# The scans of a hybrid recurrent layer: where the next chunk's level matrices, the read-outs and the second attention stand in the order of work

**Trace summary.** The page is one execution under the profiler, slowest core; times in us unless marked ns, Lnnn a source line. Parts: engine busy times, 40 slices in busy tenths (PEclk is TensorE's granted clock), DMA queues, the critical chain, the costliest instruction groups (busy, mean ns, idle before and its releaser), DMA issues. The chain is left out here.

```text
span 3506.5 us, 90832 instructions
## 1 busy us (share of the span) xinstructions
PE 3151.4 (90%) x37105; PEld 2875.5 (82%) x37105; DVE 2283.7 (65%) x4484; ACT 1617.0 (46%) x2917; POOL 873.0 (25%) x1232
## 2 busy tenths in 40 slices
PE   7899989999689999999959981799999999999996
PEld 3887867777489889999947760699999999999996
DVE  4575549995478778778867768455555555555555
ACT  2313756665445445444446540344444444444454
POOL 0110000000066666666622200111121111111213
PEclk8999999999799999999979985799999999999998
DMA  5465336665644554444356632565566555655685
GB/s 177 126 182 172 85 99 197 201 201 156 179 109 103 130 135 102 107 106 98 79 155 193 179 105 96 170 194 181 182 200 203 188 189 185 193 181 184 205 291 186
DMA packets 583428, 561.43 MB, mean 160 GB/s; under 512 B 211550, under 2 KB 527262, under 8 KB 582138
## 3 DMA queue, kind: packets, MB, share of 16 engines
q1 hardware_dynamic: 547084, 447.27, 42.7%
q0 software_dynamic: 36016, 109.52, 10.6%
HBM read 418.33 MB, written 138.33 MB: 159 GB/s over the span
## 5 line engine op out<-in xcount | busy, mean ns | idle before, releaser
L3431 DVE TENSOR_TENSOR exp_wlo<-exp_raw,exp_whi 128x2048 fp32r<-128x2048 f32 x192 | 440.0, 2293 | 364.1 <-ACT exp_whi L3332 356.5
L3332 ACT CAST exp_whi<-exp_raw 128x2048 fp32r<-128x2048 f32 x189 | 360.1, 1905 | 75.0 <-DMA exp_raw<-in_w_up 73.5
L1030 PE MATMUL mix_acc<-proj_hThi,mix_wlo 128*128 128x448 f32 (+3 forms) x920 | 357.8, 389 | 14.5 <-DVE mix_wlo L1398 14.5
L1030 PE MATMUL mix_acc<-proj_hTlo,mix_whi 128*128 128x448 f32 (+3 forms) x920 | 335.9, 365 | 0.0
L1030 PE MATMUL mix_acc<-proj_hThi,mix_whi 128*128 128x448 f32 (+3 forms) x920 | 335.7, 365 | 0.0
L3261 PE MATMUL moe_o<-moe_hidhi,exp_wlo 128*128 128x272 f32 x1024 | 308.3, 301 | 2.6 <-DVE moe_hidlo L3545 2.6
L3261 PE MATMUL moe_g<-moe_xThi,exp_wlo 128*128 128x272 f32 x1024 | 300.4, 293 | 1.0 <-DVE moe_xTlo L3435 1.0
L3261 PE MATMUL moe_o<-moe_hidhi,exp_whi 128*128 128x272 f32 x1024 | 298.4, 291 | 0.0
L3261 PE MATMUL moe_g<-moe_xThi,exp_whi 128*128 128x272 f32 x1024 | 297.6, 291 | 0.0
L3261 PE MATMUL moe_u<-moe_xThi,exp_wlo 128*128 128x272 f32 x1024 | 297.1, 290 | 0.0
L3261 PE MATMUL moe_u<-moe_xThi,exp_whi 128*128 128x272 f32 x1024 | 296.9, 290 | 0.0
(11 more groups left out here) (391 smaller groups left out, 8557.9 us busy)
## 6 DMA issues: line engine op xcount, KB each, us to landing
exp_raw<-in_w_gate SPq DMA_DIRECT2D x64, 1024.0 KB, 5.1
exp_raw<-in_w_up SPq DMA_DIRECT2D x64, 1024.0 KB, 5.1
exp_raw<-in_w_down SPq DMA_DIRECT2D x64, 1024.0 KB, 5.1
scn_plain<-rec SPq DMA_DIRECT2D x68, 384.0 KB, 3.6
rec<-mix_arena SPq DMA_DIRECT2D x24, 896.0 KB, 4.3
proj<-mix_out POOLq DMA_DIRECT2D x88, 224.0 KB, 2.5
scn_grc<-grec SPq DMA_DIRECT2D x136, 128.0 KB, 3.7
mix_arena<-in_w_ada SPq DMA_DIRECT2D x12, 1024.0 KB, 6.3
```

Of the source, the lines that this page charges most:

```text
L1030: mm = pe.matmul(acc[n % ACCS][0:width, 0:tn], wt[:, k, 0:width], hT[hp][:, k, t0:t0 + tn], start=k == 0 and i == 0, stop=k == KD - 1 and ...
L3332: act.copy(w[k % RING][0][:, :, :], raw[k % RAW][:, :, :]).then_inc(hi_done[k % RING], 1)
L3431: dve.tensor_tensor(w[k % RING][1][:, :, :], raw[k % RAW][:, :, :], w[k % RING][0][:, :, :], ALU.subtract).then_inc(lo_done[k % RING], 1)
```

**Old kernel.**

| what | value |
| --- | --- |
| time, median of 3 (lowest to highest) | 3511.6 us (3509.75 to 3511.67) |
| the profiled execution's own time | 3508.28 us |
| its span in the profile | 3506.5 us |
| PE / PEld (weight load) / DVE / ACT / POOL busy share of the span | 90% / 82% / 65% / 46% / 25% |
| mean granted TensorE clock | 0.951 of full speed |
| products of the scans' levels (scn_U, scn_Ys), first and last start | 972.7 to 1767.3 us |

**Reference program.**

```python
def step(S, inp):                       # RWKV-7, per token and head
    r_t, w_t, kk_t, a_t, v_t, k_t = inp
    sa = jnp.einsum('dbhij,dbhj->dbhi', S, -kk_t)
    S = S * w_t[..., None, :] + sa[..., None] * (kk_t * a_t)[..., None, :] + v_t[..., None] * k_t[..., None, :]
    return S, jnp.einsum('dbhij,dbhj->dbhi', S, r_t)
...
def step(S, inp):                       # GLA, per chunk of 64 tokens
    qc, kc, vc, lac = inp
    b = jnp.cumsum(lac, axis=2)
    diff = b[:, :, :, None] - b[:, :, None, :]
    dec = jnp.exp(jnp.where(mask, diff, -jnp.inf))
    att = jnp.einsum('dbthk,dbshk,dbtshk->dbhts', qc, kc, dec)
    o = jnp.einsum('dbhts,dbshv->dbthv', att, vc) + jnp.einsum('dbthk,dbhkv->dbthv', qc * jnp.exp(b), S)
    bl = b[:, :, -1]
    S = S * jnp.exp(bl)[..., None] + jnp.einsum('dbshk,dbshv->dbhkv', kc * jnp.exp(bl[:, :, None] - b), vc)
    return S, o
```

**Patch.** TensorE now does the next chunk's `strict` right after `joined(1)` and not after `keys_by_token`. `grown(1)` stands ahead of both `read_out`s, not between them. The attention of group 1 is split: levels 0 to 3 ahead of `grown(4)`, the rest behind it. `grown(5)` stands ahead of `old_state_out(0)`. VectorE's masking of the level matrices, its `pairs` and `attention_masked(0)` move ahead likewise. `pairs` reads the identity from a copy in PSUM, made once.

```diff
--- before.py
+++ after.py
@@ -1781,12 +1781,14 @@
         pL = [bank[7][:, HW * g:HW * (g + 1)] for g in range(G)]
         g1, g2 = [bank[4], bank[6]], [bank[5], bank[7]]
         pOld = [g1[g][:, HW:2 * HW] for g in range(G)]
+        eye_ps = bank[7][:, G * HW:G * HW + C]
 
         def each(name):
             return [st.sem(f"{name}_{g}") for g in range(G)]
 
         def rings(name):
             return [st.sem(f"{name}_{u}") for u in range(NB)]
+        eye_there = st.sem("eye_there")
         con_in, rec_in, grec_in = st.sem("con_in"), rings("rec_in"), rings("grec_in")
         lm_done, u0_done, t0_done, kr_done, rk_done, bk_done = (each(n) for n in (
             "lm_done", "u0_done", "t0_done", "kr_done", "rk_done", "bk_done"))
@@ -2033,6 +2035,7 @@
             def _(pe):
                 pe.wait_ge(con_in, 48)
                 pe.wait_ge(state0, 3 * G)
+                pe.wait_ge(eye_there, 1)
 
                 def heads(out, lhsT, rhs, start=True, stop=True):
 
@@ -2169,15 +2172,17 @@
                             mm = heads(cols(pKT[g], j, C), kh[g][:, j, :], eye)
                     mm.then_inc(kT_mm, 1)
 
-                def attention(g, c):
+                def attention(g, c, levels):
                     u = c % NB
-                    for e in (bk_done if g == 0 else kT_done):
-                        pe.wait_ge(e, c + 1)
-                    if g:
-                        pe.wait_ge(lm_done[1], min(c + 2, NCH))
-                    pe.wait_ge(kf_done[g], c + 1)
-                    pe.wait_ge(qf_done[g], c + 1)
-                    for l in range(NA):
+                    if levels.start == 0:
+                        for e in (bk_done if g == 0 else kT_done):
+                            pe.wait_ge(e, c + 1)
+                        pe.wait_ge(kf_done[g], c + 1)
+                        pe.wait_ge(qf_done[g], c + 1)
+                    if g and levels.stop == NA:
+                        for e in u0_done:
+                            pe.wait_ge(e, min(c + 2, NCH))
+                    for l in levels:
                         for j in range(GN):
                             out = cols(g1[g] if l < CA else g2[g], l % CA * GN + j, C)
                             if l < LEVELS:
@@ -2226,27 +2231,28 @@
                     joined(c, 1)
                     if c in (NCH_CTX - 1, NCH_CTX):
                         states_turned(c)
+                    if c + 1 < NCH:
+                        strict(c + 1)
                     values_seen(c)
+                    grown(c, 1)
                     read_out(0, c)
-                    grown(c, 1)
                     read_out(1, c)
                     joined(c, 2)
                     state_seen(c)
                     grown(c, 2)
                     keys_by_token(c)
-                    if c + 1 < NCH:
-                        strict(c + 1)
                     joined(c, 3)
                     keys_turned(c)
                     grown(c, 3)
-                    attention(0, c)
+                    attention(0, c, range(NA))
                     joined(c, 4)
+                    attention(1, c, range(CA))
                     grown(c, 4)
-                    attention(1, c)
+                    attention(1, c, range(CA, NA))
                     joined(c, 5)
                     gla_added(0, c)
+                    grown(c, 5)
                     old_state_out(0, c)
-                    grown(c, 5)
                     corrected(0, c)
                     corrected(1, c)
                     gla_output(0, c)
@@ -2268,6 +2274,8 @@
                     for seg in range(2):
                         dve.memset(gSs[seg][g][:, :, :], 0.0).then_inc(state0, 1)
                 dve.wait_ge(con_in, 48)
+                dve.tensor_copy(eye_ps, eye).then_inc(eye_there, 1)
+                dve.wait_ge(eye_there, 1)
 
                 def strict(g, c):
 
@@ -2278,7 +2286,7 @@
                 def pairs(g, c):
                     u, t = Ui[c % 2][g], Ti[c % 2][g]
                     dve.wait_ge(lm_done[g], c + 1)
-                    dve.tensor_tensor(u[:, :, :], LM[c % 2][g][:, :, 0, :], eye.unsqueeze(1).to_broadcast([P, UN, C]), ALU.add).then_inc(u0_done[g], 1)
+                    dve.tensor_tensor(u[:, :, :], LM[c % 2][g][:, :, 0, :], eye_ps.unsqueeze(1).to_broadcast([P, UN, C]), ALU.add).then_inc(u0_done[g], 1)
                     dve.wait_ge(u0_done[g], c + 1)
                     dve.transpose(t[:, :, :].rearrange("p j t -> p (j t)"), u[:, :, :].rearrange("p j t -> p (j t)")).then_inc(t0_done[g], 1)
 
@@ -2364,25 +2372,26 @@
                     joined(c, 1)
                     if c in (NCH_CTX - 1, NCH_CTX):
                         states_turned(c)
+                    if more:
+                        strict(0, c + 1)
                     values_seen(0, c)
                     values_seen(1, c)
                     turned(c, 1)
                     read_out(0, c)
                     read_out(1, c)
                     joined(c, 2)
+                    if more:
+                        strict(1, c + 1)
                     turned(c, 2)
+                    if more:
+                        pairs(0, c + 1)
                     joined(c, 3)
                     if more:
-                        strict(0, c + 1)
+                        pairs(1, c + 1)
                     turned(c, 3)
-                    if more:
-                        strict(1, c + 1)
-                        pairs(0, c + 1)
                     joined(c, 4)
+                    attention_masked(0, c)
                     turned(c, 4)
-                    if more:
-                        pairs(1, c + 1)
-                    attention_masked(0, c)
                     joined(c, 5)
                     attention_summed(0, c)
                     attention_masked(1, c)
```

**Effect.** Faster: a run takes 1.2% less time than it did.

The changed kernel took 3468.05 us (median of 4 runs, 3465.03 to 3469.34) against 3511.64 us (3509.75 to 3513.39): ratio 0.9875, 95% interval 0.986 to 0.9891, a gain of 44 us. Taken again in a later group of runs it took 3481.82 us against 3516.99 us, ratio 0.990 (0.9884 to 0.9917), a gain of 35 us. Kernels of one group are compared with the kernel before of that group; between groups only the ratios are.

What follows compares the result with a forecast made beforehand. The prediction took TensorE to bound the scans: 0.9 us a chunk won less 0.4 given back leaves 0.5, times 33 or 34 chunks about 17 us, hence 3494 us, with a range of 3476 to 3512 us.

Steps and rivals of the forecast that it cites:

- TensorE bounds the scans, and only its idle time can be won.: Scans: TensorE's matmuls are busy 95.47 us in 100; the change only reorders its work, so only idle time is winnable.
- The waits at level 4 and ahead of the corrected products, 0.9 us a chunk.: TensorE's weight loads idle 0.7 us a chunk behind Ys, 0.4 before corrected products; of up to 1.1, 0.9 counted as won.
- 0.4 us a chunk comes back at joined(3) and grown(3).: VectorE's earlier second level mask delays the level-2 turn; joined(3) waits 0.1 to 0.4 us, grown(3) a little; 0.4 counted lost.
- The identity in PSUM changes next to nothing.: VectorE's pairs additions, reading the identity from PSUM: next to no effect claimed, as they aren't on TensorE's path.
- The sum: Scans: 0.9 us a chunk won less 0.4 given back, times 33 or 34 chunks, about 17 us.
- the net, 0.5 us a chunk: Scans: gain claimed per chunk, 0.9 us won from the two waits less 0.4 us given back.

**Why the prediction was too cautious.**

The main cause of the faster kernel: in the scans TensorE no longer waits for VectorE and ScalarE. From 1000 to 1720 us its matmuls had waited 16.5 us for VectorE's Ys and 2.4 us for ScalarE's U, and now wait for neither; all that is left but 0.5 us is put down to "issue". The two steps with these waits, joined(4) and grown(5), took 1.02 us less a chunk on average, and the head of the chunk (joined(1) up to the read-outs) 0.35 us less; a step's time runs from its first weight load to that of the next step. A chunk takes 22.48 us and not 23.52 us on average over chunks 4 to 31, and the scans' levels, from the first to the last, take 40.4 us less, where the two profiled spans differ by 40.2. The forecast was 3494 us, 18 us of gain, with 3476 us as the lower end; the kernel took 3468 us.

- *TensorE bounds the scans, and only its idle time can be won.* Right: the count of matmuls is the same, the granted clock in the scans is 1.00 but for 6.8 us at 0.50 in the kernel before, and the stretches ahead of and behind the scans' levels differ by some 2.5 us each, one longer and one shorter.
- *The waits at level 4 and ahead of the corrected products, 0.9 us a chunk.* Right, even a little low: joined(4) to the next step fell from 1.58 to 0.88 us on average and grown(5) from 1.09 to 0.77 us, 1.02 us together (at the median from 1.72 to 0.70 and from 1.07 to 0.69). With the attention split and the level matrices left late, joined(4) took 0.78 us on average and 0.70 at the median; with the matrices early, the identity in PSUM and no split, 1.21 and 1.03. So at the median the early order alone closes two thirds of the gap at level 4, and the matmuls put between joined(4) and grown(4) close all of it. With old_state_out(0) put back ahead of grown(5), grown(5) took 0.47 us more again, and the kernel 3488.1 us (ratio 0.9931).
- *0.4 us a chunk comes back at joined(3) and grown(3).* This step failed: nothing came back there. At the median keys_by_token takes 0.52 us up to the step behind it, and keys_turned 0.47 us up to grown(3), in both kernels. The forecast had VectorE's second level mask delay the level-2 turn by 0.4 us, and joined(3) wait for the end of that turn, with no slack left once strict was gone. Neither came so. The mask starts right behind Ys(2), 0.38 us ahead of grown(2), where VectorE had idled before, so the turn ends 0.17 us later, not 0.4. And joined(3) can begin with group 0, whose turn is done 0.26 us before that of group 1: TensorE began it 0.11 us after the first turn and came to group 1 0.19 us after the second. Likewise joined(3) and keys_turned, 1.16 us together, covered pairs(0) and Ys(3).
- *A term that was missing: the head of the chunk.* It fell from 4.24 to 3.89 us (strict left out). The forecast had no term for it. Strict behind joined(1) covers a wait of 0.16 us for VectorE's gS, and read-outs side by side save two changes between 64*64 and 64*128 tiles, about 0.15 us each. With grown(1) put back between them the kernel took 3492.44 us, ratio 0.9934, against 0.9900 and 0.9875 for the changed kernel.
- *The identity in PSUM changes next to nothing.* Wrong as a reading of this change. With the identity in SBUF and all the rest as changed, the kernel took 3564.6 us, 83 us more. The early place of pairs falls where GpSimd multiplies out of SBUF without a pause, and VectorE's addition of two SBUF operands then took 1578 ns on average (328 ns with one operand in PSUM) and up to 4.6 us, TensorE waited for what stood behind it, and its granted clock fell: 0.95 on average from 1000 to 1700 us, not 1.00. With the early matrices alone and the identity in SBUF the kernel was 99 us slower than before; with the identity in PSUM it was 22 us faster. The sum didn't suffer, because it let the pairs last no longer than before, 0.34 us, which the PSUM copy preserves. But that old duration held only because GpSimd idled at their old place (8.23 us of idle time ahead of its next instruction), and the forecast took it along without asking what GpSimd does at the new one.
- *What was given back, and wasn't forecast.* "Issue" waits rose from 15.6 to 26.1 us (the last section says what these are), and old_state_out(1) now waits for VectorE's second attention mask, 0.18 us a chunk on average. The fastest chunk fell from 22.98 to 21.17 us, 1.8 us, but the average one by 1.04 us, and 0.91 without one chunk of 29.52 us of the kernel before, in which TensorE stood still for 3.68 us of "issue" and then ran at a granted clock of 0.50 for 6.8 us.

So what was wrong is the net, 0.5 us a chunk: with 1.02 us from the two waits, 0.35 us at the head, nothing lost at level 3, and about 0.3 us given back in the attention and grown(4) steps behind joined(4), it was 1.04 us (the other steps, up and down, all but cancel). How the gain divides among the parts is known only roughly: by itself the early place (with PSUM) gave 0.51%, all the rest 0.57%, both together 1.0 to 1.25%.

**What to carry to other kernels.**

Before an instruction of VectorE is moved, look up what GpSimd does at its new place: with two SBUF operands it may wait there for all of GpSimd's uninterrupted work, and one operand in PSUM takes it out of that. Where TensorE works through a chain of dependent steps, look for an independent piece, whole or cut, whose length matches the answer time of the other engine: here 0.93 us of attention closed a gap of 1.02 us. Put pieces of one tile shape side by side. When several pieces move ahead, work out a delay from the time at which each starts, and a wait from the first group that is needed: the delay forecast as 0.4 us was 0.17, and cost nothing. Gaps of under 0.1 us between steps, which the lists of waits leave out, are worth adding up where a chunk has thirty steps.

**What the runs showed of the hardware.**

**VectorE was held through several GpSimd instructions, not one.** The addition of 4.38 us ended 0.2 us after the last of eight GpSimd instructions that followed one another without a pause. The Trainium skill, "SBUF — State Buffer", SBUF: two separate sides, describes the shared port pair as a lock that the first comer holds for its whole instruction. The trace agrees that one side is blocked wholly, and shows that it can stay blocked over a row of the other side's instructions.

**A wait of TensorE can cost more than its length.** With the early level matrices and the identity in SBUF, TensorE waited 3.78 us in the chunk shown, and its granted clock was then 0.50 (1.2 GHz) from 1544.90 to 1548.30 us. Attention(0), which runs there, took 2.71 us at the median of the chunks, against 1.63 in the same order of work with the identity in PSUM. The mean granted clock from 1000 to 1700 us was 0.95 and 1.00.

**The rest of TensorE's idle time comes at even distances of its own instructions.** Here is one of these waits in the changed kernel, in the middle of a run of like matmuls:

```profile
1504.05 1.02 PEld L2043 LDWEIGHTS scn_b<-scn_QF,scn_KF 64*64 64x64 f32 x32
...
1505.87 0.54 PEld L2043 LDWEIGHTS scn_b<-scn_QF,scn_KF 64*64 64x64 f32 x16 [0.80 <-issue]
```

In the records of the weight loads from 1000 to 1725 us, gaps of over 0.35 us were listed with the number of loads before them. They fall on a grid of 124.8 loads (124.9 in the kernel before), so of 250 matmul and load instructions:

```
kernel                         gaps > 0.35 us   on the grid (within 3 loads)   us on the grid
before                              47                    20                       18.9
changed                             35                    34                       29.6
changed, once more                  46                    45                       43.9
early matrices, PSUM                30                    28                       25.1
read-outs apart                     37                    36                       33.9
```

A point taken at random is on the grid 6 times in 100. Moreover 32 of the 35 gaps of the changed kernel end 2.2 to 2.9 us after a transfer on the queues that the page calls "instruction" has begun, which 19% of random moments do. So these are waits for the engine's instructions, as far as the trace can tell; no run altered the code's length or its fetching, and the cause is argued and not shown. Between one in five and one in four of the grid points have such a gap in the two traces of the changed kernel. The Trainium skill, "Runtime: NRT & Kernel Launch", Instruction fetch mechanics, has the sequencer fetch 256 instructions at a time and calls the cost of a boundary mostly hidden. The distance agrees with the trace (250 and the few waits between them); the cost, if these gaps are it, is 30 to 44 us in 725 in the changed kernel, and so not hidden.

Two things follow. Before, these gaps partly ran beside the wait for Ys: in the five chunks of the kernel before in which attention(0) took over 2.5 us and not 1.63, joined(4) took 1.03 us, and in others up to 1.86. With the change joined(4) takes 0.70 us in such chunks, as in most others, so a gap in attention(0) shows in full: one reason why 1.8 us saved in the fastest chunk became 1.04 us in the mean. And they vary: the profiled run of 3499.7 us has 14.3 us more of them than that of 3468.2 us, nearly half of the difference between these two runs of one kernel, and has 10.2 us at a granted clock of 0.50 in the scans, where the other has none. Differences of 10 us between kernels of this size, such as those of the two small swaps, can't be read finely from four or five runs each.
